# Attention core: VectorE alternates its reads of new scores with their maxima and with the low parts of old values

## The chip, the cores and the metric

The kernel runs on one core of one Trainium2 chip. The metric is the device time of one execution in microseconds. Three executions of the kernel before gave 3749.26, 3754.13 and 3757.56 us, so the median is 3754.13 us.

## The reference

Two blocks follow each other on 512 tokens of width 1024. Only two pieces of the second block are touched here, both attentions with a softmax:

```
def memory_cross_attention(q_mem, mem_n, w_mem_kv, q_gain, k_gain):
    ...
    s = jnp.einsum('bshe,bmhe->bhsm', q, k) * ATTN_SCALE
    p = jax.nn.softmax(s, axis=-1)
    out = jnp.einsum('bhsm,bmhe->bshe', p, v)

def dilated_group_attention(q, k, v, bias_table, window, dilation):
    ...
    s = jnp.einsum('brnqhe,brnkhe->brnhqk', qb, kk) * ATTN_SCALE + bias
    s = jnp.where(allowed[:, None], s, NEG_INF)
    mx = jnp.max(s, axis=-1, keepdims=True)
    p = jnp.exp(s - mx)
    den = jnp.sum(p, axis=-1)
    out = jnp.einsum('brnhqk,brnkhe->brnqhe', p, vv) / den
    lse = mx + jnp.log(den)
```

The first layer attends from 4 heads to 256 memory tokens. The second layer does the same and also has 12 dilated heads in three groups, whose outputs are weighted by a softmax over the groups' `lse`. The kernel takes the maximum and the sum over the three groups together.

## The kernel before

Everything else of the kernel (projections, experts, feed forward) is left as it is. Both attentions are built by one function, `attention` (L2411), which is called once behind the first layer's recurrent cell (the "first attention", with 4 heads) and once in the second layer (the "second attention", with 16 heads). It stands alone in a block of its own: before it and after it all engines meet.

The 512 tokens are four tiles of 128. The work is cut into units, one per tile and bunch of heads. The first attention has bunches of 2 and 2 heads, so 8 units (u0 to u7). The second has bunches of 6, 6 and 4, so 12 units (u0 to u11). The bunches of 6 hold two heads of each dilated group, whose scores are 128 to 512 wide depending on the tile; the bunch of 4 holds the memory heads, 256 wide.

Each engine walks the same software pipeline, an order written out by hand over an index i that runs from -1 to the number of units plus one:

- TensorE (`score`, `turn`, `product`): all scores of unit i+1 first, then for each head of unit i-2 the transposes of its weights and the product with the values of the head in front of it. There are four banks for scores, so a score waits until the score four places ahead of it has been read. A transposition waits for the weights and for ScalarE's copy of the transposition two places ahead. A product waits for that copy, and the first of a pair also for the low part of the pair two ahead (two banks for values).
- VectorE: `read` of every score of unit i+1 from its bank, with scale and bias; `weigh` of unit i-1 (sum, reciprocal, and one multiplication for each head); `low`, the low half of the values, one for each pair of heads of unit i-2, shifted by one pair; `tops` of unit i+1: a row maximum for each head, the maximum over groups, and the negated maximum that ScalarE's exponentials take.
- ScalarE: head by head `copy` of a transposition of unit i-2, `exp` of a head of unit i, and for each pair `values`, the high half, which `low` waits for. The first `exp` of a unit waits for its `tops`.

The order of VectorE's row of work is what the change touches (`tops` L2530 to L2540, `weigh` L2542, `low` L2554, and the loop L2562 to L2571):

```
for new in members(i + 1):
    read(new)
if 0 <= i - 1 < U:
    weigh(i - 1)
for old in members(i - 2):
    if old % 2 and old > 1:
        low(old // 2 - 1)
if i + 1 < U:
    tops(i + 1)
```

The helper `beside(i, j)` walks the heads of two units side by side. As units three apart are of the same bunch, unit i+1 and unit i-2 always have the same number of heads.

Of the kernel before, what the change touches and what calls it, by code (L numbers as in the profile page):

```python
# [27 lines left out]
AX = mybir.AxisListType.X  # L28
# [2382 lines left out]
def attention(m, heads, space, bunches):  # L2411
# [5 lines left out]
    nc = m.nc  # L2417
    H = len(heads)
    units = [(t, bunch) for t in range(TT) for bunch in bunches]
    U = len(units)  # L2420
    at = [0] + list(itertools.accumulate(len(bunch) for _, bunch in units))
    N = at[U]
    wide = lambda t, h: (heads[h].span(t)[1] - heads[h].span(t)[0]) * P
# [10 lines left out]
    top, negtop = space.take(4, W), space.take(4, W)  # L2434
    den, inv = space.take(4, W), space.take(4, W)
    s_done = Count(m, "att_scores_done", N)
    s_read = Count(m, "att_scores_read", N)
# [9 lines left out]
    def own(bunch):  # L2447
        return len({heads[h].group for h in bunch})
# [6 lines left out]
    def scores(g):  # L2455
        t, h = sequence[g]
        return kept[t % 2][h][:, 0:wide(t, h)]

    def members(i):
        return range(at[i], at[i + 1]) if 0 <= i < U else range(0)  # L2460

    def beside(i, j):

        a, b = members(i), members(j)
        for k in range(max(len(a), len(b))):
            yield a[k] if k < len(a) else None, b[k] if k < len(b) else None

    with nc.Block() as block:
# [43 lines left out]
        @block.vector  # L2512
        def _(dve):
            order = m.vector_order

            def read(g):
                t, h = sequence[g]
                src = m.bank[g % 4][:, 0:wide(t, h)]
                dve.wait_ge(s_done.sem, s_done.base + g + 1)
                if t >= 2:  # L2520

                    dve.wait_ge(turned.sem, turned.base + g - 2 * H + 1)
                if heads[h].bias is None:
                    ins = nc.vector.tensor_scalar(scores(g), src, heads[h].scale(t), None, ALU.mult)
                else:
                    ins = nc.vector.scalar_tensor_tensor(out=scores(g), in0=src, scalar=heads[h].scale(t), in1=heads[h].bias(t),
                                                         op0=ALU.mult, op1=ALU.add)
                ins.then_inc(s_read.sem, 1)

            def tops(i):  # L2530
                tp, ng = top[:, i % 4, :], negtop[:, i % 4, :]
                bunch = units[i][1]
                n, G = len(bunch), own(bunch)
                dve.wait_ge(s_read.sem, s_read.base + at[i + 1])
                for k in range(n):
                    ins = nc.vector.reduce_max(tp[:, k:k + 1], scores(at[i] + k), AX)
                order.step(dve, ins)
                for k in range(G, n, G):
                    order.step(dve, nc.vector.tensor_tensor(tp[:, 0:G], tp[:, 0:G], tp[:, k:k + G], ALU.max))
                nc.vector.tensor_scalar(ng[:, 0:G], tp[:, 0:G], -1.0, None, ALU.mult).then_inc(top_ready.sem, 1)  # L2540

            def weigh(i):  # L2542
                dn, iv = den[:, i % 4, :], inv[:, i % 4, :]
                bunch = units[i][1]
                n, G = len(bunch), own(bunch)
                dve.wait_ge(exp_done.sem, exp_done.base + i + 1)
                for k in range(G, n, G):
                    order.step(dve, nc.vector.tensor_tensor(dn[:, 0:G], dn[:, 0:G], dn[:, k:k + G], ALU.add))
                order.step(dve, nc.vector.reciprocal(iv[:, 0:G], dn[:, 0:G]))
                for k in range(n):  # L2550
                    w = scores(at[i] + k)
                    nc.vector.tensor_scalar(w, w, iv[:, k % G:k % G + 1], None, ALU.mult).then_inc(p_ready.sem, 1)

            def low(pair):  # L2554
                t, h = sequence[2 * pair]
                place = slice(t * P, (t + 1) * P)
                dve.wait_ge(v_high.sem, v_high.base + pair + 1)
                nc.vector.tensor_tensor(m.n_lo[:, heads[h].chunk, place], m.bank[6 + pair % 2][:, 0:P],
                                        m.n_hi[:, heads[h].chunk, place].bitcast(FP), ALU.subtract)\
                  .then_inc(v_read.sem, 1)  # L2560

            for i in range(-1, U + 2):  # L2562
                for new in members(i + 1):
                    read(new)
                if 0 <= i - 1 < U:
                    weigh(i - 1)
                for old in members(i - 2):
                    if old % 2 and old > 1:
                        low(old // 2 - 1)
                if i + 1 < U:  # L2570
                    tops(i + 1)  # L2571
            low(N // 2 - 1)

# [948 lines left out]
```

## Time and profile before

| | us |
|---|---|
| median of three executions | 3754.13 |
| the profiled execution, whole | 3765.82 |
| its span, first to last instruction | 3763.7 |
| first attention (2298 to 2328) | 30 |
| second attention (3222 to 3356) | 134 |
| TensorE busy in the span | 3595.0 (96%) |
| VectorE busy in the span | 2147.1 (57%) |

The profiled execution lies 11.7 us above the median and 8.3 us above the slowest of the three. The two attentions together are 164 us of the span, 4.4%. As they stand in blocks of their own, what they take longer or shorter is added to or taken from the whole. In them TensorE is busy for 135.36 us, VectorE for 106.85 and ScalarE for 82.12, so no engine is full and the waits between them set the length.

### The profile page before, as it was taken

Reading aid. Unit: us, or ns where it says so; the run is one execution under the profiler, and the core shown is the slowest. Engines: PE = TensorE matmul, PEld = TensorE weight load, DVE = VectorE, ACT = ScalarE, POOL = GpSimd, SP = SyncE. Lnnn points to the kernel's source line nnn. Section 1 sums busy time; section 2 is a strip of 40 time slices with the busy share of each in tenths; the row PEclk is TensorE's granted clock in tenths of the full one; section 3 lists DMA queues with packets and bytes.
Section 4 is the critical chain, followed back from the end, with each engine's and each line's share of the span. In section 5 each row is a group of like instructions: output and inputs, shape, how many; then the busy total and the mean of one; then the engine's idle time right before and its main releaser. Section 6 shows DMA issues by size and latency. Waiting matters only on the chain. (4 is left out here: it accounts for less than half of the span.)

```text
span 3763.7 us, 50380 instructions
## 1 busy us (share of the span) xinstructions
PE 3595.0 (96%) x17260; PEld 3060.1 (81%) x17260; DVE 2147.1 (57%) x3425; ACT 1415.9 (38%) x2561; POOL 1926.4 (51%) x1466
## 2 busy tenths in 40 slices
PE   7988999999989989999999998999999999899999
PEld 5746899898989989897888775888878888568887
DVE  5875499785799977765332636533253332554330
ACT  2342455574333334344332434322232222443222
POOL 0453477445778867764554432555445544025454
PEclk9999999999999999999999998999999999789999
DMA  4202254467999988952233210223322233012223
GB/s 182 73 17 84 97 167 161 145 220 257 366 365 402 387 311 341 349 204 89 95 96 98 99 58 28 95 95 96 99 84 96 99 94 130 12 35 95 100 91 94
DMA packets 170409, 565.16 MB, mean 150 GB/s; under 512 B 15121, under 2 KB 55185, under 8 KB 152756
## 3 DMA queue, kind: packets, MB, share of 16 engines
q1 hardware_dynamic: 151860, 429.52, 33.4%
q0 software_dynamic: 18432, 134.23, 9.0%
q8 instruction: 56, 0.92, 0.1%
q14 instruction: 61, 0.50, 0.0%
HBM read 516.23 MB, written 47.45 MB: 150 GB/s over the span
## 5 line engine op out<-in xcount | busy, mean ns | idle before, releaser
L294 POOL TENSOR_TENSOR weight_low<-weight_ring,weight_high 128x512 fp32r<-128x512 f32 x1264 | 1733.6, 1394 | 1691.8 <-ACT weight_high L266 1440.9
L308 PE MATMUL banks<-normed_high,weight_high 128*128 128x512 f32 (+1 forms) x2528 | 950.3, 376 | 27.6 <-DVE normed_low L917 8.8
L309 PE MATMUL banks<-normed_low,weight_high 128*128 128x512 f32 (+1 forms) x2528 | 939.9, 372 | 0.0
L266 ACT ACTIVATE weight_high<-weight_ring 128x512 fp32r<-128x512 f32 x632 | 398.5, 630 | 1352.2 <-PE banks L315 1290.2
L315 PE MATMUL banks<-normed_high,weight_low 128*128 128x512 f32 (+1 forms) x2528 | 573.9, 368 | 8.5 <-POOL weight_low L294 8.2
L308 PEld LDWEIGHTS banks<-normed_high,weight_high 128*128 128x128 f32 x2528 | 484.3, 192 | 98.4 <-issue 25.0
L309 PEld LDWEIGHTS banks<-normed_low,weight_high 128*128 128x128 f32 x2528 | 483.8, 191 | 61.4 <-issue 2.3
L315 PEld LDWEIGHTS banks<-normed_high,weight_low 128*128 128x128 f32 x2528 | 461.9, 188 | 71.0 <-POOL weight_low L294 12.0
L268 ACT ACTIVATE weight_high<-weight_ring 128x512 fp32r<-128x512 f32 (+1 forms) x632 | 389.4, 616 | 87.1 <-PE banks L315 78.1
L2094 DVE TENSOR_TENSOR square<-square,banks 128x512 f32<-128x512 f32 x88 | 60.5, 688 | 402.0 <-PE banks L315 398.9
L308 PE MATMUL banks<-parked_high,weight_high 128*128 128x384 f32 x768 | 258.6, 337 | 21.8 <-DVE parked_low L1628 17.9
L309 PE MATMUL banks<-parked_low,weight_high 128*128 128x384 f32 x768 | 257.4, 335 | 0.0
L2116 DVE SCALAR_TENSOR_TENSOR residual<-banks,residual 128x512 f32<-128x512 f32 x32 | 22.1, 692 | 362.9 <-PE banks L315 362.9
L308 PE MATMUL banks<-hidden_high,weight_high 128*128 128x512 f32 x576 | 224.1, 389 | 0.0
L309 PE MATMUL banks<-hidden_low,weight_high 128*128 128x512 f32 x576 | 224.1, 389 | 0.0
L1570 DVE SCALAR_TENSOR_TENSOR picked_rows<-picked_rows,banks 128x1024 f32<-128x1024 f32 x128 | 155.6, 1216 | 62.6 <-DMA picked_rows<-in_expert_rows,picked_experts 62.1
L308 PE MATMUL banks<-middle_high,weight_high 128*128 128x512 f32 x448 | 177.9, 397 | 1.7 <-DVE middle_low L525 1.7
L309 PE MATMUL banks<-middle_low,weight_high 128*128 128x512 f32 x448 | 174.4, 389 | 0.0
L308 PEld LDWEIGHTS banks<-parked_high,weight_high 128*128 128x128 f32 x768 | 144.9, 189 | 24.9 <-DVE parked_low L1628 19.5
L1576 DVE SCALAR_TENSOR_TENSOR banks<-picked_rows,picked_weight,banks 128x1024 f32<-128x1024 f32 x128 | 164.1, 1282 | 0.0
L1559 POOL DMA_INDIRECT picked_rows<-in_expert_rows,picked_experts x128 | 134.7, 1052 | 43.6 <-DVE banks L1576 26.5
L315 PE MATMUL banks<-parked_high,weight_low 128*128 128x384 f32 x768 | 153.2, 341 | 0.0
(373 smaller groups left out, 5556.9 us busy)
## 6 DMA issues: line engine op xcount, KB each, us to landing
weight_ring<-in_experts SPq DMA_DIRECT2D x256, 512.0 KB, 6.7
weight_ring<-in_ffn_gate SPq DMA_DIRECT2D x88, 512.0 KB, 3.2
weight_ring<-in_ffn_up SPq DMA_DIRECT2D x88, 512.0 KB, 3.2
weight_ring<-in_ffn_down SPq DMA_DIRECT2D x64, 512.0 KB, 3.5
expert_gates<-spread_space SPq DMA_DIRECT2D x6, 4096.0 KB, 13.3
parked_space<-expert_gates SPq DMA_DIRECT2D x24, 768.0 KB, 10.1
parked_space<-parked_activations SPq DMA_DIRECT2D x20, 768.0 KB, 12.4
weight_ring<-in_a_w_in SPq DMA_DIRECT2D x28, 512.0 KB, 3.2
```

The lines of the kernel that those rows point to most:

```text
L266: m.nc.scalar.activation(m.w_hi[:, s % PARTS, 0:HALF], m.ring[:, s, 0:HALF], ACT.Copy).then_inc(m.half_high, 1)
L268: m.nc.scalar.activation(m.w_hi[:, s % PARTS, HALF:width], m.ring[:, s, HALF:width], ACT.Copy).then_inc(m.high, 1)
L294: m.nc.gpsimd.tensor_tensor(m.w_lo[:, s % PARTS, at], m.ring[:, s, at], m.w_hi[:, s % PARTS, at].bitcast(FP), ALU.subtract).then_inc(done, 1)
L308: m.nc.tensor.matmul(out, w_hi, hi(c), start=(first and c == 0), stop=False)
L309: m.nc.tensor.matmul(out, w_hi, lo(c), start=False, stop=False)
L315: ins = m.nc.tensor.matmul(out, w_lo, hi(c), start=False, stop=(last and c == chunks - 1))
L1559: m.nc.gpsimd.indirect_dma_start(picked.rows[:, k % ROWS, :], None, io["expert_rows"], bass.IndirectOffsetOnAxis(ap=picked.expert[:, k:k + ...
L1570: m.nc.vector.scalar_tensor_tensor(out=halves[:, 0], in0=halves[:, 0], scalar=1.0, in1=picked.token, op0=ALU.mult, op1=ALU.mult, accum_out ...
L1576: m.nc.vector.scalar_tensor_tensor(out=picked.total, in0=halves[:, 1], scalar=picked.weight[:, k:k + 1], in1=picked.total, op0=ALU.mult, o ...
L2094: nc.vector.tensor_tensor(tile, tile, m.bank[2 * v + 1][:, :], ALU.mult).then_inc(product.sem, 1)
L2116: ins = nc.vector.scalar_tensor_tensor(out=x, in0=m.bank[c % 4][:, :], scalar=0.5, in1=x, op0=ALU.mult, op1=ALU.add)
```

## The change

It moves instructions on VectorE alone; it adds and removes none that computes. The maximum of a head no longer stands in a batch at the end of a turn but behind the read of the head after it; only the last one stays at the end. The low parts are taken between the reads, one behind every second read, and `weigh` goes to the middle of the turn. Each maximum gets a wait on its own engine's read.

```
+            def own_top(i, g):
+                k = g - at[i]
+                dve.wait_ge(s_read.sem, s_read.base + g + 1)
+                return nc.vector.reduce_max(top[:, i % 4, k:k + 1], scores(g), AX)
+
             def tops(i):
                 tp, ng = top[:, i % 4, :], negtop[:, i % 4, :]
                 bunch = units[i][1]
                 n, G = len(bunch), own(bunch)
-                dve.wait_ge(s_read.sem, s_read.base + at[i + 1])
-                for k in range(n):
-                    ins = nc.vector.reduce_max(tp[:, k:k + 1], scores(at[i] + k), AX)
-                order.step(dve, ins)
+                order.step(dve, own_top(i, at[i + 1] - 1))
...
             for i in range(-1, U + 2):
-                for new in members(i + 1):
-                    read(new)
-                if 0 <= i - 1 < U:
+                steps = list(beside(i + 1, i - 2))
+                for k, (new, old) in enumerate(steps):
+                    if new is not None:
+                        read(new)
+                        if new > at[i + 1]:
+                            own_top(i + 1, new - 1)
+                    if old and old % 2 and old > 1:
+                        low(old // 2 - 1)
+                    if k == len(steps) // 2:
+                        weigh(i - 1)
+                if not steps:
                     weigh(i - 1)
-                for old in members(i - 2):
-                    if old % 2 and old > 1:
-                        low(old // 2 - 1)
-                if i + 1 < U:
+                if 0 <= i + 1 < U:
                     tops(i + 1)
             low(N // 2 - 1)
```

In these rows `mlstm_space` is the memory of the first attention and `dilated_space` that of the second: scores, weights and small columns all lie in it. `banks` are TensorE's results, `normed_low` the low part. VectorE, a turn in the middle of the first attention, before:

```order
L2524 TENSOR_SCALAR mlstm_space<-banks 128x256 x2
L2549 RECIPROCAL mlstm_space<-mlstm_space 128x2
L2552 TENSOR_SCALAR mlstm_space<-mlstm_space 128x256 x2
L2558 TENSOR_TENSOR normed_low<-banks,normed_high 128x128
L2536 TENSOR_REDUCE mlstm_space<-mlstm_space 128x1 x2
L2540 TENSOR_SCALAR mlstm_space<-mlstm_space 128x2
```

Two reads, then the weighing (reciprocal and two multiplications), the low part, and two maxima with the negation. The same turn on VectorE in the changed kernel:

```order
L2524 TENSOR_SCALAR mlstm_space<-banks 128x256 x2
L2533 TENSOR_REDUCE mlstm_space<-mlstm_space 128x1
L2562 TENSOR_TENSOR normed_low<-banks,normed_high 128x128
L2553 RECIPROCAL mlstm_space<-mlstm_space 128x2
L2556 TENSOR_SCALAR mlstm_space<-mlstm_space 128x256 x2
L2533 TENSOR_REDUCE mlstm_space<-mlstm_space 128x1
L2542 TENSOR_SCALAR mlstm_space<-mlstm_space 128x2
```

The weighing has moved from in front of the low part to behind it, and one of the two maxima has moved up. VectorE, the turn of the second attention that reads unit 6, before:

```order
L2526 SCALAR_TENSOR_TENSOR dilated_space<-banks,dilated_space 128x256 x2
L2526 SCALAR_TENSOR_TENSOR dilated_space<-banks,dilated_space 128x384 x4
L2548 TENSOR_TENSOR dilated_space<-dilated_space 128x2 x2
L2549 RECIPROCAL dilated_space<-dilated_space 128x2
L2552 TENSOR_SCALAR dilated_space<-dilated_space 128x256 x6
L2558 TENSOR_TENSOR normed_low<-banks,normed_high 128x128 x3
L2536 TENSOR_REDUCE dilated_space<-dilated_space 128x1 x6
L2539 TENSOR_TENSOR dilated_space<-dilated_space 128x2 x2
L2540 TENSOR_SCALAR dilated_space<-dilated_space 128x2
```

And the first two thirds of that turn in the changed kernel, up to the fifth read:

```order
L2526 SCALAR_TENSOR_TENSOR dilated_space<-banks,dilated_space 128x256 x2
L2533 TENSOR_REDUCE dilated_space<-dilated_space 128x1
L2562 TENSOR_TENSOR normed_low<-banks,normed_high 128x128
L2526 SCALAR_TENSOR_TENSOR dilated_space<-banks,dilated_space 128x384
L2533 TENSOR_REDUCE dilated_space<-dilated_space 128x1
L2526 SCALAR_TENSOR_TENSOR dilated_space<-banks,dilated_space 128x384
L2533 TENSOR_REDUCE dilated_space<-dilated_space 128x1
L2562 TENSOR_TENSOR normed_low<-banks,normed_high 128x128
L2552 TENSOR_TENSOR dilated_space<-dilated_space 128x2 x2
L2553 RECIPROCAL dilated_space<-dilated_space 128x2
L2556 TENSOR_SCALAR dilated_space<-dilated_space 128x256 x6
L2526 SCALAR_TENSOR_TENSOR dilated_space<-banks,dilated_space 128x384
```

The first low part now stands behind two reads and one maximum, where it stood behind six reads and the weighing; four reads, five maxima, two low parts and the weighing now stand behind it.

## Rows read from the trace of the kernel before

**Rows 1.** Windows over both attentions: busy us (instructions), granted clock (PEclk), DMA share, GB/s.

```profile
2298.00:2328.00 30.00, 26.10 (x129) 15.80 (x129) 20.66 (x74) 17.17 (x58) 0.30 (x1) 0.76 0.00 1
3222.00:3356.00 134.00, 109.26 (x550) 68.42 (x551) 86.19 (x282) 64.95 (x227) 0.62 (x1) 0.77 0.00 1
```

**Rows 2.** Waits of the second attention: waiter, releaser, us in total, times, longest.

```profile
DVE normed_low L2558 <- ACT normed_high L2594: 41.0, 24, 3.6
PE banks L2490 <- DVE dilated_space L2526: 10.3, 5, 2.8
...
PE banks L2481 <- DVE normed_low L2558: 6.8, 4, 2.4
```

**Rows 3.** Timeline, first attention: start, us, engine, line, operation, [idle <-releaser].

```profile
2314.91 0.29 DVE L2558 TENSOR_TENSOR normed_low<-banks,normed_high 128x128 fp32r<-128x128 f32 x1 [0.87 <-ACT normed_high L2594]
...
2319.34 0.36 ACT L2589 ACTIVATE mlstm_space<-banks 128x256 f32<-128x256 f32 x1
2319.38 0.15 DVE L2549 RECIPROCAL mlstm_space<-mlstm_space 128x2 f32<-128x2 f32 x1
2319.57 0.62 DVE L2552 TENSOR_SCALAR mlstm_space<-mlstm_space 128x256 f32<-128x256 f32 x2
...
2319.98 0.44 PE L2499 MATMUL banks<-constants,mlstm_space 128*128 128x128 f32 x2 [0.53 <-DVE mlstm_space L2552]
...
2320.09 0.26 ACT L2594 ACTIVATE normed_high<-banks 128x128 fp32r<-128x128 f32 x1
...
2320.39 0.29 DVE L2558 TENSOR_TENSOR normed_low<-banks,normed_high 128x128 fp32r<-128x128 f32 x1 [0.20 <-ACT normed_high L2594]
2320.45 0.38 ACT L2589 ACTIVATE mlstm_space<-banks 128x256 f32<-128x256 f32 x1
...
2320.93 0.44 PE L2499 MATMUL banks<-constants,mlstm_space 128*128 128x128 f32 x2
...
2324.11 0.44 PE L2499 MATMUL banks<-constants,mlstm_space 128*128 128x128 f32 x2
...
2326.97 0.29 DVE L2558 TENSOR_TENSOR normed_low<-banks,normed_high 128x128 fp32r<-128x128 f32 x1 [0.56 <-ACT normed_high L2594]
```

**Rows 4.** Timeline, second attention, the turn that reads unit 6 and the next start.

```profile
3263.15 3.06 DVE L2526 SCALAR_TENSOR_TENSOR dilated_space<-banks,dilated_space 128x256 f32<-128x256 f32 x6
...
3267.20 0.27 ACT L2594 ACTIVATE normed_high<-banks 128x128 fp32r<-128x128 f32 x1
...
3268.29 0.28 DVE L2558 TENSOR_TENSOR normed_low<-banks,normed_high 128x128 fp32r<-128x128 f32 x1
...
3271.49 2.57 DVE L2536 TENSOR_REDUCE dilated_space<-dilated_space 128x1 f32<-128x256 f32 x6
...
3274.56 1.93 DVE L2526 SCALAR_TENSOR_TENSOR dilated_space<-banks,dilated_space 128x256 f32<-128x256 f32 x4
```

**Rows 5.** Timeline, second attention, the turn that reads unit 10 and the next start.

```profile
3310.18 3.51 DVE L2526 SCALAR_TENSOR_TENSOR dilated_space<-banks,dilated_space 128x256 f32<-128x256 f32 x6
...
3313.81 1.14 DVE L2552 TENSOR_SCALAR dilated_space<-dilated_space 128x256 f32<-128x256 f32 x4
...
3318.53 0.27 ACT L2594 ACTIVATE normed_high<-banks 128x128 fp32r<-128x128 f32 x1
...
3321.57 3.11 DVE L2536 TENSOR_REDUCE dilated_space<-dilated_space 128x1 f32<-128x256 f32 x6
...
3325.19 1.66 DVE L2524 TENSOR_SCALAR dilated_space<-banks,dilated_space 128x256 f32<-128x256 f32 x4
```

**Rows 6.** Windows at a gap of TensorE in the second attention, columns as in rows 1.

```profile
3272.00:3277.00 5.00, 2.41 (x8) 0.89 (x4) 4.60 (x13) 0.00 (x0) 0.00 (x0) 0.78 0.00 0
3277.00:3282.00 5.00, 5.00 (x20) 3.11 (x20) 2.44 (x8) 2.78 (x10) 0.00 (x0) 0.54 0.00 0
```

**Rows 7.** Timeline of TensorE, first attention: two transpositions at the lower clock.

```profile
2308.05 0.69 PE L2499 MATMUL banks<-constants,mlstm_space 128*128 128x128 f32 x2
...
2309.71 0.69 PE L2499 MATMUL banks<-constants,mlstm_space 128*128 128x128 f32 x2
```

More of the change, by code:

```diff
@@ L2542, in weigh @@
             def weigh(i):
+                if not 0 <= i < U:
+                    return
                 dn, iv = den[:, i % 4, :], inv[:, i % 4, :]
```

## The prediction

> **What bounds the kernel now.** I read the busy times by window first. Outside the two attentions nothing is moved, so the question is only 30 us and 134 us of the span [rows 1]. In both TensorE is busy for 82 to 87% and VectorE for 64 to 69%; neither is full, and waits decide. So the waits came next [rows 2]. In the second attention VectorE idles 41.0 us for ScalarE's high half of the values, always ahead of a low part. TensorE idles 10.3 us for reads of scores, and 6.8 us for low parts. The first two are the two sides of one loop. VectorE takes the maxima of unit i+1 in one batch after its last low part; TensorE by then has done its transpositions and four scores, and waits for the next read, which stands behind the batch. The timeline then shows a turn in detail, for the first attention [rows 3] and the second [rows 4, 5].
>
> **The change, part by part.** No computing instruction is added or removed, and TensorE's and ScalarE's orders are the same, so only the places of VectorE's waits count.
>
> The 80 maxima each have a wait of their own on the read one place ahead; 64 of these waits are new. That read has ended when its follower has, so I take them at nothing. What no row shows is the pitch of a read followed by a maximum. A batch of six reads takes 3.06 us, 0.51 each [rows 4]; if alternation added or saved 0.08 us per instruction (on the 2.57 us of six maxima [rows 4], 0.43 each, that is a fifth), the ten alternating instructions of a turn would give 0.8 us, in some six turns that VectorE sets 4.8 us either way. I take zero, and keep both ends.
>
> First attention (2 heads a unit). Before, the turns that are not held up by TensorE are 2.74 us long: two of them lie between the low parts at 2314.91 and 2320.39 [rows 3]. Weighing stands ahead of the low part and is hidden in the wait for it. After the change the low part comes first, and weighing behind it is waited for by the transposition. That makes a new loop, each step read from rows 3: low part to reciprocal 0.20 (a low part ends some 0.09 after the next starts); reciprocal to multiplication 0.19 (2319.38, 2319.57); multiplication to first transposition 0.41 (2319.98); to the second 0.95 (2320.93); transposition to copy 0.47 (2319.98, 2320.45); copy over exponential to high half 0.75 (2319.34, 2320.09); high half to low part 0.30 (2320.39). Sum 3.27 us, against 2.74. The first low part that suits this is that at 2314.91; those before it are alike in both orders, as there is no low part yet or TensorE is late. Three loops on, the low part of turn 7 falls at 2314.91 + 3 x 3.27 = 2324.72. The end is worse, since the two last weighings wait for a low part too, where they stood ahead of all waits. Weighing of u6 lets its transposition start at 2324.72 + 0.80 = 2325.52; second transposition +0.95, copy +0.47, high half +0.27, low part +0.30: 2327.51; then weighing of u7 and its transposition at 2328.31. Before, that stood at 2324.11, and from there to the end (2326.97 + 0.29) only TensorE and ScalarE are at work. So the first attention becomes 4.2 us longer. Bounds: 2.6 us if the three loops stayed at 2.74 and only the end grew (3 x 0.53 = 1.6 less); 7.5 if TensorE falls to its lower clock in the new waits, where the pitch of two transpositions is 1.66 instead of 0.95 and each takes 0.69 instead of 0.44 [rows 7, 3].
>
> Second attention (6, 6, 4 heads). Here the batch's price falls, but VectorE now stops early in the turn. Turn of rows 4, before: start 3263.15, next start 3274.56, 11.41 us. VectorE's work in it: reads and weighing 5.14 (to 3268.29), three low parts 0.6, maxima and what follows 3.07 (3271.49 to 3274.56), together 8.8. In the new order two reads and one maximum, 1.3 us, precede the first low part, and the high half for it comes at 3267.20, so the low part is possible 4.35 us after the start. Its wait for the transpositions used to be filled with six reads and the weighing, 5.14 us. Now 7.5 us of work stand behind it: 4.35 + 7.5 = 11.85 us, 0.45 longer. Five maxima that left the end (2.1 us) come back as idle time earlier. The second low part's value is there before VectorE gets to it.
>
> Turn of rows 5, before 15.01 us (3310.18 to 3325.19). It weighs only four heads (1.14 us) and its maxima are dearer (3.11). The second low part, possible at 3318.53 + 0.30, is 8.65 us after the start; then low part 0.2, weighing 1.35, two reads and two maxima 2.4 (512 wide), low part 0.2, last maximum and its followers 1.05: 13.85 us, 1.15 shorter. By the same walk the eight turns that read u3 to u10 change by +0.3, -0.7, +1.0, +0.5, -0.5, -0.3, -1.1 and -1.1 us, -1.9 together. Turns before them are full on VectorE in both orders. Of the 6.8 us that TensorE waits for low parts [rows 2] most goes, since these now come ahead of the weighing; but it then waits at the reads behind them, so in the middle this gives nothing. Only at the last of the four, where no scores follow, it gives some 0.6 us. The part behind that is TensorE's alone. Sum -2.5 us; bounds -7 (the pitch at its lower end) and +6 (pitch and the lower clock).
>
> Sum: +4.2 - 2.5 = +1.7 us. On the profiled execution that is 3765.8 + 1.7 = 3767.5; this one lies 11.7 above the median of three, and carried over to the median the forecast is 3754.1 + 1.7 = 3755.8 us. A measurement of this kernel can tell about 0.2%, 7.5 us, so this is no change that can be measured.
>
> **Rivals.**
> Faster: the batch's end decides and the early stop doesn't. Then the waits of TensorE for reads (10.3 us) and low parts (6.8 us) [rows 2] mostly go, 17 us, less the 4.2 of the first attention: 3741. The condition is that the first low part finds its value ready. For it speaks that VectorE is idle for a third of the stretch; against it that the high half of rows 4 comes 4.35 us after the start whatever VectorE does, as it hangs on two scores, two transpositions and two copies. The Trainium skill, Perfetto Trace Analysis, section Optimizing Scalar/DVE Operations, says that where VectorE is not full but causes bubbles elsewhere, breaking work up lets things be done sooner; by that rule this is the outcome. The trace agrees on the bubbles, not on the reason.
>
> Slower: TensorE's clock. In the second attention the granted clock falls after a gap: TensorE was busy 2.41 of 5 us, and in the next 5 us, fully busy, it had 0.54 of full speed, near the lower of its two levels, 1.2 GHz [rows 6]. The new order cuts such a gap into several short ones, as scores 3 and 4 of the next unit now wait for reads one at a time. If that keeps the clock at the lower level through the turns that have the higher one now, each transposition with its product costs 0.7 us more (1.66 less 0.95 [rows 7, 3]): two ahead of the first low part in seven turns of the second attention, 10 us, and five loops of the first, 3.5 us. With the sum above that is 3769. It decides from some ten such pairs on. Against it: TensorE's work between waits stays the same, and the long gap at the end of a turn does not grow by much. The Trainium skill, TensorE: Matmul & The Clock Gate, section A second HAM failure mode: psum-queue depth-cycling, says that frequent short idles between groups of matmuls make the clock swing between both levels; by it this rival would be likelier than I put it.
>
> That the change doesn't do what it says: the scheduler is none, the order is written out, so this is excluded by the instruction rows.
>
> **How the numbers follow.** Forecast (both terms as above, anything from -7 to +7 us) 0.72; faster rival, in part or whole, 0.10; slower rival, or a first attention at its upper bound together with dearer alternation, 0.18. So faster by over 0.2% 0.10, within 0.2% 0.72, slower 0.18. The range takes the forecast's bounds and reaches to the slower rival: 3746 to 3768; the faster rival's full size and the slower one's end are left out.
>
> **What would show it.** In the first attention: lows 3.3 us apart instead of 2.74, transpositions waiting for the multiplication on every turn, and the end 4 us later. In the second: VectorE's idle time ahead of the low parts stays near 41 us but moves to the first or second low part of a turn; TensorE's wait for low parts nearly goes, its wait for reads stays; the turn of u6 about 0.5 us longer and that of u10 about 1 us shorter. It is wrong if the second attention changes by more than 7 us, if the granted clock of either differs by over 0.1, or if a maximum behind a read takes over 0.1 us longer than in its batch.

## The result, and the profile after

The changed kernel takes 3770.57 us, the median of 20 executions (3760.81 to 3786.36). The kernel before, timed beside it, takes 3762.14 (3748.13 to 3770.86). The ratio is 1.0027, with a 95% interval of 1.0014 to 1.0039: 5 to 15 us slower, where the forecast was +1.7 us and a time of 3755.8.

The profiled execution of the changed kernel took 3761.72 us and its span is 3759.6, which is shorter than the 3763.7 of before. That has nothing to do with the change: TensorE reaches the first score of the first attention at 2293.56 us here and at 2298.91 before, through work that is the same in both. In five profiles of the two kernels this start lies anywhere from 2286.37 to 2308.54. From the end of the first attention to the start of the second it is 895.2 to 895.7 us in all of them, and 408.1 from the end of the second to the end of the span. So I read the change from the two attentions alone, each from its first score to the next stage's first matmul. In this pair of profiles the first became 34.69 us (29.00 before) and the second 128.00 (132.42). The second pair has 33.29 (27.37) and 135.84 (132.89). One profile can't tell how the second changed; the experiments do.

The windows over both attentions after the change (columns as in [rows 1]):

```profile
2293.00:2329.00 36.00, 28.82 (x131) 17.37 (x132) 20.15 (x73) 17.87 (x59) 0.96 (x1) 0.74 0.00 1
3223.00:3352.00 129.00, 115.76 (x550) 69.83 (x551) 84.22 (x280) 64.48 (x227) 0.73 (x1) 0.79 0.00 1
```

VectorE does the same work as in [rows 1], 84 us in the second attention (86 there), and the granted clock is within 0.02 of what it was there. TensorE is busy for longer in the second attention, 115.76 us for 109.26, with the same 550 instructions; the part on why the prediction was wrong comes back to that.

The first attention's timeline (start, us, engine, line, operation, idle before). L2562 is the low part, L2553 the reciprocal, L2556 the multiplication of the weighing:

```profile
2310.71 0.29 DVE L2562 TENSOR_TENSOR normed_low<-banks,normed_high 128x128 fp32r<-128x128 f32 x1 [1.95 <-ACT normed_high L2603]
...
2314.24 0.29 DVE L2562 TENSOR_TENSOR normed_low<-banks,normed_high 128x128 fp32r<-128x128 f32 x1 [0.98 <-ACT normed_high L2603]
...
2317.53 0.29 DVE L2562 TENSOR_TENSOR normed_low<-banks,normed_high 128x128 fp32r<-128x128 f32 x1 [0.76 <-ACT normed_high L2603]
2317.74 0.15 DVE L2553 RECIPROCAL mlstm_space<-mlstm_space 128x2 f32<-128x2 f32 x1
2317.93 0.62 DVE L2556 TENSOR_SCALAR mlstm_space<-mlstm_space 128x256 f32<-128x256 f32 x2
...
2318.34 0.44 PE L2499 MATMUL banks<-constants,mlstm_space 128*128 128x128 f32 x2 [1.33 <-DVE mlstm_space L2556]
...
2320.83 0.29 DVE L2562 TENSOR_TENSOR normed_low<-banks,normed_high 128x128 fp32r<-128x128 f32 x1 [1.75 <-ACT normed_high L2603]
...
2321.64 0.44 PE L2499 MATMUL banks<-constants,mlstm_space 128*128 128x128 f32 x2 [1.33 <-DVE mlstm_space L2556]
...
2323.65 0.29 DVE L2562 TENSOR_TENSOR normed_low<-banks,normed_high 128x128 fp32r<-128x128 f32 x1 [1.80 <-ACT normed_high L2603]
...
2324.46 0.44 PE L2499 MATMUL banks<-constants,mlstm_space 128*128 128x128 f32 x2 [0.85 <-DVE mlstm_space L2556]
```

VectorE waits for ScalarE's high half, does the low part and only then the weighing, and TensorE's transposition waits 0.85 to 1.33 us for that weighing. Each transposition leads to the next high half, so the three engines stand in one ring. Its length is the distance between two low parts: 3.29 and 3.30 us, 2.74 in [rows 3].

The waits of the second attention (waiter, releaser, us in total, times, longest), to be read beside [rows 2]:

```profile
DVE normed_low L2562 <- ACT normed_high L2603: 40.4, 19, 5.6
...
PE banks L2490 <- DVE dilated_space L2526: 6.2, 10, 1.2
...
PE banks L2490 <- DVE dilated_space L2524: 2.4, 2, 1.3
...
PE banks L2481 <- DVE normed_low L2562: 1.5, 1, 1.5
```

TensorE's wait for low parts went from 6.8 to 1.5 us and the one for these reads (L2526) from 10.3 to 6.2, ten short ones for five long ones. VectorE's wait for the high half kept its size, 40.4 for 41.0. Its longest piece is 5.6 us now, in the turn of u10, for 3.6 before, and what stands behind such a piece is new. VectorE's timeline in the turn that reads unit 6 shows this with a piece of 3.06 us, to be read beside [rows 4] (L2526 read, L2533 maximum, L2552 to L2556 weighing):

```profile
3264.32 0.96 DVE L2526 SCALAR_TENSOR_TENSOR dilated_space<-banks,dilated_space 128x256 f32<-128x256 f32 x2
3265.20 0.41 DVE L2533 TENSOR_REDUCE dilated_space<-dilated_space 128x1 f32<-128x256 f32 x1
3268.67 0.29 DVE L2562 TENSOR_TENSOR normed_low<-banks,normed_high 128x128 fp32r<-128x128 f32 x1 [3.06 <-ACT normed_high L2603]
3268.88 0.61 DVE L2526 SCALAR_TENSOR_TENSOR dilated_space<-banks,dilated_space 128x384 f32<-128x384 f32 x1
3269.40 0.41 DVE L2533 TENSOR_REDUCE dilated_space<-dilated_space 128x1 f32<-128x256 f32 x1
3269.73 0.61 DVE L2526 SCALAR_TENSOR_TENSOR dilated_space<-banks,dilated_space 128x384 f32<-128x384 f32 x1
3270.25 0.54 DVE L2533 TENSOR_REDUCE dilated_space<-dilated_space 128x1 f32<-128x384 f32 x1
3270.71 0.28 DVE L2562 TENSOR_TENSOR normed_low<-banks,normed_high 128x128 fp32r<-128x128 f32 x1
3270.91 0.35 DVE L2552 TENSOR_TENSOR dilated_space<-dilated_space 128x2 f32<-128x2 f32 x2
3271.29 0.17 DVE L2553 RECIPROCAL dilated_space<-dilated_space 128x2 f32<-128x2 f32 x1
3271.49 1.67 DVE L2556 TENSOR_SCALAR dilated_space<-dilated_space 128x256 f32<-128x256 f32 x6
3273.07 0.61 DVE L2526 SCALAR_TENSOR_TENSOR dilated_space<-banks,dilated_space 128x384 f32<-128x384 f32 x1
...
3276.29 0.88 DVE L2526 SCALAR_TENSOR_TENSOR dilated_space<-banks,dilated_space 128x256 f32<-128x256 f32 x2
```

Two reads and a maximum, then 3.06 us of nothing, and from 3268.67 on 7.6 us of work without a gap, the 2.16 of weighing among it. The turn is 11.97 us, against 11.41 before and 11.85 predicted. The rows also show the pitch that no row of before could: the 384-wide reads at 3268.88 and 3269.73 are followed after 0.52 us each, the 256-wide maximum at 3269.40 after 0.33, and the 384-wide one at 3270.25 after 0.46. A turn's batch in [rows 4] has 0.51 for a read of this mixture and 0.43 for a maximum. Alternating costs nothing and saves nothing.

### The profile page after: what moved, and what is told of

Read it like the earlier page. It is cut to its first block and busy times, and to the rows that moved or that the text cites. A ratio compares the mean times of both kernels' runs of the same rounds, so it can differ in the third digit from the quotient of the medians.

```text
span 3759.6 us, 50380 instructions
## 1 busy us (share of the span) xinstructions
PE 3598.0 (96%) x17260; PEld 3060.4 (81%) x17260; DVE 2152.4 (57%) x3425; ACT 1415.6 (38%) x2561; POOL 1919.6 (51%) x1466
## 5 line engine op out<-in xcount | busy, mean ns | idle before, releaser
L308 PE MATMUL banks<-parked_high,weight_high 128*128 128x384 f32 x768 | 260.3, 339 | 22.7 <-DVE parked_low L1628 15.2
```

Source lines behind the costliest of these rows:

```text
L308: m.nc.tensor.matmul(out, w_hi, hi(c), start=(first and c == 0), stop=False)
```

## The experiments

**Six passes and second profiles.** One profile has one pass through each attention, and the two attentions are 4% of the span. So in both kernels I let each attention run six times in a row. The difference of the two kernels' times is then six times what the change does, and each profile has six passes to compare.

```
+    for _ in range(6):
+        space.at = values_at
         attention(m, memory_heads(...), space, [[0, 1], [2, 3]])
...
+    kept_at = space.at
+    for _ in range(6):
+        space.at = kept_at
         attention(m, heads, space, bunches)
```

> The kernel before with each of the two attentions run six times in a row (same inputs, same output). It gives six samples of either attention in one execution. Expected near 3762 + 5 x 161 = 4570 us by the spans of the profile (29 and 132 us), with the samples of one attention within 2 us of each other if its length does not depend on the phase of TensorE's clock. If it does (clock theory), the samples spread by 5 us or more and go with the granted clock of their stretch.

> The changed kernel with each attention run six times. Forecast theory: first attention 4 us longer, second 2 to 4 us shorter than in before_x6, so the whole differs from before_x6 by 6 x 1.5 = 9 us. Clock theory: the first attention 4 us longer, the second in part of its samples longer by 5 to 10 us at a lower granted clock, so the whole is 6 x 8 = 48 us above before_x6. Theory of a cost outside the attentions (code, the stage behind them): the difference does not grow with the repeats, some 7 + 9 = 16 us, and shows between the last low part and the next stage.

> The kernel before as it is, a second profiled execution. Forecast theory: 29.0 and 132.4 us again. Clock theory: a spread of several us here too, so that one pair of profiles can't give the difference.

> The changed kernel as it is, a second profiled execution. Forecast theory: both attentions as in the first profile (34.7 and 128.0 us from TensorE's first score to the next stage's first matmul). Clock theory: the second attention differs by several us, with its granted clock.

Measured: 4549.45 us before (4538.95 to 4559.5) and 4583.5 after (4578.97 to 4592.32). The 34 us between them are 5.7 per pass. The difference grows with the repeats, so a cost outside the attentions, which was to make some 16 us in all, is not the explanation; 34 us is neither the 9 of the forecast theory nor the 48 of the clock theory. The second profiled executions took 3759.67 us before and 3761.4 after. The passes of the profiles, in us:

```
first attention,  before six-fold:  30.54  27.51  27.48  27.48  30.04  27.90
first attention,  after six-fold:   32.97  33.18  32.44  32.30  32.45  32.68
second attention, before six-fold: 129.52 131.64 126.83 130.76 128.68 131.25
second attention, after six-fold:  132.87 129.92 131.18 132.85 131.96 131.52
```

The first attention's passes in the two orders don't overlap in length; the second's do. Passes of the second differ by several us though their instructions are the same, by 4.8 in the order of before, which is close to the 5 us that the clock theory named as its sign. Why they do is looked at below.

**The new order in one attention alone.** A flag keeps the order of before in the other attention; each attention runs six times.

```
+    mixed = len(units[0][1]) == 2      # first_only; != 2 in second_only
...
+                if mixed:
                     steps = list(beside(i + 1, i - 2))
                     ...
+                else:
+                    for new in members(i + 1):
+                        read(new)
+                    weigh(i - 1)
+                    ...
```

> Both attentions six times. The new order of VectorE in the first attention only; the second keeps the order of before. Theory A (the loss is the first attention's 4.7 us and 1.3 of the second): six times 4.7 above the kernel before six-fold, 4549 + 28 = 4577 us; first attention 32.4 to 33.3 us, second 127 to 133. Theory B (the prediction's sizes: +4.2 and -2.5): 4549 + 25 = 4575 us, so this kernel tells the theories apart only together with the next one. Theory C (the two influence each other through the clock that the first leaves behind): second attention outside 127 to 133.

> Both attentions six times. The new order of VectorE in the second attention only; the first keeps the order of before. Theory A (the second loses 1.3 us): 4549 + 8 = 4557 us, second attention 131 to 132 in the mean of six. Theory B (the prediction's -2.5): 4549 - 15 = 4534 us, second attention 128. The first stays at 27.5 us in both.

Measured: 4585.09 us (4578.39 to 4591.23) with the new order in the first attention, 4556.56 (4550.55 to 4566.99) with it in the second. Against the 4549.45 of before that is 5.9 us a pass for the first attention and 1.2 for the second; against the 4583.5 of the whole change the same two runs leave 4.5 for the first and -0.3 for the second. What they give for the second is no more than the runs' spread. The passes agree. In all six-fold profiles the first attention takes 32.7 us in the new order and 27.9 in the old (means of 12 each), +4.8. In single passes it is 34.00 (3) and 28.19 (2), +5.8. The second takes 131.48 in the new order (15 passes, from 128.00 to 135.84) and 131.36 in the old (14 passes, from 126.83 to 133.34). So nearly all of the loss lies in the first attention, and the second neither gains nor loses a measurable amount: 0.1 us by the passes, -0.3 to 1.2 by the times. Theory C, that the first attention acts on the second through the clock, stays open: with the new order in the first attention alone, the second takes 132.5 us in the mean and 133.1 to 133.4 in three passes, in the six-fold kernel before 129.8, and its order is the same in both.

**Why one stage differs from pass to pass.** The turn that reads unit 7, in the order of before, is 14.16 us in the profile from which I predicted, and 11.5 in three of the 14 passes. (In this part and in the table of turns further down, a turn goes from the negation that ends one unit's maxima to the one that ends the next's.) The windows of this turn in the kernel before and in a pass of its six-fold form (columns as in [rows 1]):

```profile
3274.49:3288.65 14.16, 13.03 (x62) 7.82 (x62) 8.06 (x24) 6.32 (x22) 0.00 (x0) 0.76 0.00 0
```

```profile
3401.59:3413.06 11.47, 10.32 (x62) 6.35 (x62) 7.98 (x24) 6.21 (x22) 0.00 (x0) 1.00 0.00 1
```

And the turn that reads unit 9, in the new order, in the changed kernel and in its second profiled execution:

```profile
3295.38:3308.81 13.43, 11.47 (x59) 6.23 (x58) 9.95 (x27) 5.18 (x17) 0.00 (x0) 0.98 0.01 2
```

```profile
3290.68:3306.68 16.00, 14.25 (x59) 7.55 (x58) 10.04 (x28) 5.17 (x17) 0.00 (x0) 0.79 0.01 2
```

In each pair the instructions are the same, VectorE and ScalarE are equally busy, and TensorE's idle time is the same too (1.13 and 1.15, 1.96 and 1.75 us). The whole difference of 2.7 and 2.6 us is in TensorE's busy time, at a granted clock of 0.76 and 0.79 instead of 1.00 and 0.98. In the old order the turn of u9 takes 15.2 to 15.6 us in every pass; in the new one it takes 13.4 in five of the 15, 14.7 in one and 15.9 to 16.2 in nine. In that turn the new order is faster than the old at 0.98 and slower at 0.79.

**The parts of the change, one at a time.** The change has two parts: maxima among the reads, and low parts ahead of the weighing. Each is taken alone, and a third kernel has both but keeps the weighing in front. All are six-fold.

```
 # max_only: reads and maxima in turns; then weighing; then low parts
+for new in members(i + 1):
+    read(new)
+    if new > at[i + 1]:
+        own_top(i + 1, new - 1)
+weigh(i - 1)
+for old in members(i - 2):
+    if old % 2 and old > 1:
+        low(old // 2 - 1)

 # low_only: as the change, but the maxima in a batch at the turn's end
-        if new > at[i + 1]:
-            own_top(i + 1, new - 1)

 # weigh_first: as the change, with the weighing ahead of the first low part
+    if k == 1:
+        weigh(i - 1)
     if old and old % 2 and old > 1:
         low(old // 2 - 1)
-    if k == len(steps) // 2:
-        weigh(i - 1)
```

> Both attentions run six times. All reads of a turn alternate with the maxima, then the weighing, then the low parts as in the kernel before. Theory A (a low part at the head of VectorE's queue holds up the weighing behind it; the alternating maxima by themselves only take work from a turn's end): the first attention stays at the 27.5 us of before or is 0.3 to 0.5 us shorter, since its loop of 2.74 us does not contain the low part any more than before; the second is 4 to 10 us shorter than the 130.5 of before, the six-head turns by 1.7 to 2.6 us each, so the six repeats together take about 4505 us against 4549. Theory B (the alternation itself costs: each read stands behind a maximum, so TensorE's banks come free later and in pieces): the second attention is 0 to 3 us longer than before, and the whole 4550 to 4570.

> Both attentions run six times. Reads, low parts and weighing in the new order, the maxima in one batch at the end as before. Theory A: the first attention is 32.5 to 33.5 us (27.5 before), as in the changed kernel, and the second 135 to 143 (130.5 before, 131.8 changed), since the early low part's cost stays and what the maxima give is taken away; the whole about 4549 + 6 x (5.3 + 8) = 4629 us. Theory B: the first attention 32.5 as well, but the second 127 to 130, and the whole at 4560 to 4580, under the changed kernel's 4583.

> Both attentions run six times. As the changed kernel, but the weighing stands ahead of the first low part of a turn instead of behind half of the reads. Theory A: the first attention is back at 27.2 to 27.7 us, and the second at 121 to 127: the turn that reads u6 has its weighing (2.16 us) in the wait for the first low part and takes about 4.35 + 7.5 - 2.16 = 9.7 us against 11.4 before; TensorE's wait for low parts stays small; the whole 4500 to 4520 us, faster than both. Theory B: the first attention 27.5, the second as in the changed kernel, 130 to 133, the whole about 4555.

Measured, in us (means of the six passes of each profile; for the first two lines of the 12 six-fold passes in the first attention and of all passes named above in the second):

```
                       six-fold   per pass    first       second
                         time     vs before   attention   attention
order of before        4549.45        -         27.9       131.4
the change             4583.5       +5.7        32.7       131.5
maxima alone           4526.39      -3.8        27.2       126.3
low parts alone        4660.18     +18.5        33.2       143.6
weighing first         4442.65     -17.8        27.8       112.7
```

In direction theory A holds and theory B falls. The maxima among the reads gain 4 to 5 us in the second attention by themselves. The low parts ahead of the weighing lose 12 there and some 5 in the first attention. The two don't simply add up: -5.1 and +12.2 would make +7.1 us in the second attention, and the change has +0.1. Where the low parts stand early, the maxima among the reads are worth 12.1 us (143.6 less 131.5), since without them a whole batch follows behind the late weighing. Theory A's sizes were missed in all three. The maxima alone were to bring 4505 us and to shorten each six-head turn by 1.7 to 2.6; from first read to first read these turns changed by anything from -2.5 to +0.3. The low parts alone were to bring 4629 us and a second attention of 135 to 143. The weighing put back in front gives 4.9 in the first attention and 18.8 in the second, well above the 5 to 11 us that theory A's forecast for the second comes to, and the whole lies 57 us below the 4500 to 4520 forecast. In this round, on another chip, the kernel before took 3761.88 us, against 3762.04 in the first round.

Where these 18.8 us come from, turn by turn (means over 15 passes of the change and 7 of the last kernel, each named by the unit that it reads):

```
                   u3     u4    u5     u6     u7    u8     u9    u10   u11   rest
the change       10.55  10.63  7.26  12.32  13.60  6.48  15.09  15.08  6.74  21.78
weighing first    8.79   9.06  6.03   9.82  10.54  5.91  11.57  11.28  6.18  21.90
```

VectorE's timeline in the turn of u6 in the kernel with the weighing first:

```profile
3253.67 0.96 DVE L2526 SCALAR_TENSOR_TENSOR dilated_space<-banks,dilated_space 128x256 f32<-128x256 f32 x2
3254.54 0.41 DVE L2533 TENSOR_REDUCE dilated_space<-dilated_space 128x1 f32<-128x256 f32 x1
3254.87 0.34 DVE L2552 TENSOR_TENSOR dilated_space<-dilated_space 128x2 f32<-128x2 f32 x2
3255.25 0.17 DVE L2553 RECIPROCAL dilated_space<-dilated_space 128x2 f32<-128x2 f32 x1
3255.45 1.67 DVE L2556 TENSOR_SCALAR dilated_space<-dilated_space 128x256 f32<-128x256 f32 x6
3258.01 0.29 DVE L2562 TENSOR_TENSOR normed_low<-banks,normed_high 128x128 fp32r<-128x128 f32 x1 [0.90 <-ACT normed_high L2603]
3258.22 0.61 DVE L2526 SCALAR_TENSOR_TENSOR dilated_space<-banks,dilated_space 128x384 f32<-128x384 f32 x1
...
3263.47 0.88 DVE L2526 SCALAR_TENSOR_TENSOR dilated_space<-banks,dilated_space 128x256 f32<-128x256 f32 x2
```

The first low part starts 4.34 us after the turn, as in the change (4.35). In between stands the weighing instead of 2.16 us of idle time: 0.90 is left of 3.06. Behind it 5.5 us of work remain instead of 7.6, and the turn is 9.80 us, where theory A expected 9.7. The turns of u3 and u4 of the single-pass profiles show the effect of the order alone, since the granted clock is 0.50 in them in both kernels: 10.55 and 8.79 us for u3, 10.63 and 9.91 for u4. In later turns the clock is up as well (1.00 for 0.92 in the turn of u6, 1.00 for 0.79 in that of u10), and no run holds the clock fixed there. TensorE's records allow an estimate. Its transpositions and products are the same instructions in both kernels and are busy for 78.5 us in a pass of the change and for 70.7 with the weighing first (means over the same passes), so some 8 of the 18.8 us go with the clock. Of the rest, 8.7 lie in the scores (40.8 and 32.1) and 2.1 in TensorE's idle time (13.4 and 11.3).

The waits of this kernel's second attention, in its single-pass profile, and the windows of both attentions:

```profile
DVE normed_low L2562 <- ACT normed_high L2603: 26.8, 17, 3.1
...
PE banks L2481 <- DVE normed_low L2562: 3.7, 3, 1.9
PE banks L2490 <- DVE dilated_space L2526: 3.4, 4, 1.2
```

```profile
2294.00:2322.00 28.00, 25.36 (x128) 15.54 (x128) 19.88 (x72) 16.91 (x58) 0.01 (x1) 0.78 0.00 1
3217.00:3332.00 115.00, 103.74 (x550) 65.96 (x551) 84.17 (x280) 64.33 (x227) 0.58 (x1) 0.84 0.00 1
```

VectorE's idle time ahead of the low parts, 41.0 in [rows 2] and 40.4 in the change, is 26.8. From first score to the next stage the second attention of this profile takes 114.21 us; in the single-pass profile of the maxima alone it is 129.39.

**The single-pass kernels, timed.** The kernel with the weighing first, the one with the maxima alone, and the change once more, on one chip.

> The changed kernel with the weighing moved ahead of the first low part of a turn; each attention runs once. By the six-fold run the first attention is 27.3 us (33.7 in the changed kernel, 29.0 before) and the second 112.7 (131.8 and 130.5). Theory A (the place of the weighing decides): 18 to 19 us faster than the kernel before, ratio 0.995, and about 25 us faster than the changed kernel. If what the repeats show is not carried over to a single pass (rival), the ratio is 0.998 to 1.000.

> The maxima's part alone, each attention once. By the six-fold run the second attention is 126.3 us against 130.5 before and the first as before: 4 to 5 us faster than before, ratio 0.9985 to 0.9990, too little for three rounds to tell from none with certainty. If the alternation costs when it stands alone (rival), the ratio is 1.000 or above.

> The changed kernel beside the two others on the same chip. If its loss is the 4.7 us of the first attention and 1.3 of the second found so far, 6.0 us or 0.16%; the ratio on record is 1.0027 (1.0014 to 1.0039), so between 1.0010 and 1.0035 is expected.

Measured: weighing first 3742.36 us (3732.57 to 3751.5), ratio to before 0.9949, 95% interval 0.9929 to 0.9968. Maxima alone 3759.44, ratio 0.9990 (0.9969 to 1.0011), as expected too little to tell. The change 3773.41, ratio 1.0029 (1.0011 to 1.0046), the same loss as the first time. So the kernel with the weighing first beats both, the one before by some 19 us and the changed one by 31.

## Why the prediction was wrong, step by step

**First attention, +4.2 us: the mechanism was right, but one ring was left out.** The ring of low part, weighing, transposition, copy and high half was forecast at 3.27 us and measures 3.29 and 3.30. The low part behind the last full ring was to come 2.79 us later and came after 2.82, with the transposition 0.81 behind each (0.80 forecast). What the sum lacked lies ahead of these rings, where I had put the turns down as alike in both orders. In the third pass of either six-fold profile, granted 0.79 over its first 16 us, the first two low parts lie 3.30 us apart in the new order (12.15 and 15.45 us behind the start) and 2.74 in the old (12.08 and 14.82). That is another ring, 0.56 us, and this pass is 5.0 longer as a whole (32.44 for 27.48). In repeated passes the loss is 4.8 in the mean.

The pair of single profiles shows 5.7, but not all of that is the order. The low part from which the three rings start stands 17.15 us behind the attention's start (2310.71 less 2293.56), and 16.00 before (2314.91 less 2298.91), and the first of the three rings is 3.53. The first pass of the six-fold kernel before, in the old order, has this low part at 17.08 and the same 3.53 behind it. Its granted clock is 0.50 over the first 16 us, as in the changed kernel's profile, where the profile of before has 0.58.

**Second attention, -2.5 us: this step failed.** It measures +0.1 by the passes and -0.3 to +1.2 by the times. From first read to first read, as the walk took them, the turns from u3 to u10 changed by +0.2, -0.7, +1.3, +0.9, -0.1, -0.2, +0.4 and -0.1 us (means over the passes). Up to u8 the walk was off by some 0.4 at most. It failed in three turns. For u9 and u10 it had gains of 1.1 each, which came out at +0.4 and -0.1. And u11, which it left out as unchanged, is 0.6 longer in every pass (6.83 for 6.26 us, from its first read to the end of its maxima). With the weighing first u11 is back at 6.26, so it is the weighing behind the low part that costs there.

The price that the walk had wrong in u9 and u10 is TensorE's time ahead of the low parts: I took it from one execution, as if it were fixed. In u9 the gain is there in the five passes granted 0.95 to 0.98 (13.4 us); in the nine of 15.9 to 16.2 the clock is 0.75 to 0.79. In u10 the second low part was to come 8.65 us behind the turn's first read and came after 9.60 in the changed kernel's profile (3318.49 less 3308.89). Windows from that first read to TensorE's first transposition, before and after, show where the 0.95 us between them comes from (columns as in [rows 1]):

```profile
3310.18:3312.16 1.98, 1.44 (x4) 0.59 (x4) 1.98 (x5) 0.00 (x0) 0.00 (x0) 1.00 0.00 0
```

```profile
3308.89:3311.82 2.93, 2.39 (x4) 0.89 (x4) 1.20 (x4) 0.00 (x0) 0.00 (x0) 0.50 0.00 0
```

The same four score instructions are granted 1.00 before and 0.50 after, and the transpositions on which the low parts hang start 0.95 us later in the turn. The turn is 14.95 us, where 13.85 was forecast.

The eight turns from u3 to u10 together give +1.7 instead of -1.9. Part of that is paid back at the end of the attention, where 1.9 us are gained and I had 0.6.

**The sum.** +1.7 was forecast; the passes give 4.9 to 5.9 us, the six-fold kernels 5.7, and the timed single-pass kernels +8.4 with an interval of 5 to 15 (+10.5 the second time). The 2.5 to 3.5 us between the +8.4 and the others lie within that interval, and nothing in the profiles outside the attentions accounts for them; I leave them open.

**Where the steps held.** VectorE's idle time ahead of the low parts stayed at its size (40.4 us). TensorE's wait for low parts nearly went, and the turn of u6 is 0.56 longer in the profiles compared (0.5 forecast; in two of the 15 passes it took 14.5 and 14.8 us). A maximum behind a read takes no longer than in its batch, and the new waits on VectorE's own reads (60 of the 80, as each of the 20 units had one before; I had written 64) show no cost.

**Where they didn't.** TensorE's wait for reads did not stay, it fell from 10.3 to 6.2 us on the row of L2526, and it gave nothing. TensorE's whole idle time in the second attention fell too, from 23.3 us (mean of the 14 passes in the old order) to 13.4 (15 passes). But its busy time rose from 108.1 to 118.1, and 9.3 of these 10 us lie in the scores. The windows of the scores' line alone, in the two profiles (TensorE, its weight loads, granted clock):

```profile
3223.00:3356.00 133.00, 31.93 (x128) 18.25 (x128) 0.77 0.00 1
```

```profile
3223.00:3352.00 129.00, 41.37 (x128) 21.41 (x128) 0.79 0.00 1
```

Two scores of 512 columns in u10 before, and two in u9 after, both at a granted clock of 1.00, show how the same work can take longer:

```profile
3310.72 1.51 PE L2490 MATMUL banks<-shared_space,dilated_space 64*128 64x512 f32 x4 [2.79 <-DVE dilated_space L2526]
```

```profile
3305.81 2.37 PE L2490 MATMUL banks<-shared_space,dilated_space 64*128 64x512 f32 x4 [0.87 <-DVE dilated_space L2526]
```

Before, VectorE reads without a break, the second score starts 0.39 us behind the first, and both are done in 1.51 us. After, VectorE takes a maximum between the two reads, the second score starts 1.25 us behind the first, when that has ended, and the two take 2.37. The maxima are not the cause by themselves. The scores' busy time per pass is 40.8 us in the change and 38.9 with the low parts alone, the two kernels that weigh behind a low part; it is 31.5 before, 32.3 with the maxima alone and 32.1 with the weighing first. So it goes with the late weighing that the scores run one by one, and in the change this takes up what TensorE no longer waits. Why it does was not tested; that the reads then come too late to run ahead of TensorE would fit.

**The faster rival** was rejected on the ground that the high half comes 4.35 us after the turn's start whatever VectorE does. In the turn of u6 that is so, in the change (4.35) and in the kernel with the weighing first (4.34) alike; in that of u10 the first low part came 6.82 us after the start, for 5.73 before. But I took from it that the wait had to be paid, where it can be filled: the kernel that puts 2.16 us of weighing into it gains 19 us, where the rival's sum had 13 (some 8 us of that go with the clock, by the estimate above). The Trainium skill, Perfetto Trace Analysis, section Optimizing Scalar/DVE Operations, says that where these engines are not full but cause bubbles on others, "breaking up instructions may allow work to be completed sooner". No instruction is split here, only batches of them. Read that way, the breaking up of the maxima agrees (-3.8 us a pass), and that of the low parts does not (+18.5). VectorE took its row in the written order in the timelines above, so a piece that is moved forward brings its wait along, and all behind it waits too: the third read of u6 is issued only behind the low part's 3.06 us.

**The slower rival** stood on the clock falling for the whole attention, and it did not: 0.79 after and 0.77 before in the profiles. But the same turn comes at 0.76 and at 1.00 with equal idle time, so the sensitivity that it names is real, and I had counted it as a rival's price where it belonged into the forecast's own spread. That the measured 3770.6 us lies beside this rival's 3769 is chance: 8 us of it are the next point.

**The time itself.** The forecast was carried over to a median of three, 3754.1; twenty executions of the same kernel have a median of 3762.1. That alone is 8 us of the 14.8 between 3755.8 and 3770.6, and no part of the change's effect; the other 6.7 are the effect, +8.4 for +1.7.

## What to carry to other kernels

When a step with a wait is moved forward on an engine that works in order, list what then stands behind the wait and look who waits for that; a wait that can't be shortened should have ready work in front of it. Alternating two kinds of work on one engine costs nothing by itself (the pitch was that of the batch), so judge such a change by the places of its waits alone, one kind at a time. Before counting a gain of one microsecond from a turn of one profile, look at the same turn in several passes.

## What the runs showed of the hardware that I had not expected

The same turn, with the same instructions and the same idle time of TensorE, takes 11.47 or 14.16 us according to whether it is granted 1.00 or 0.76 of full speed, and which of the two it gets differs from pass to pass of one program. For the whole second attention that is a range of 126.8 to 133.3 us in the order of before and of 128.0 to 135.8 in the new one, as large as the effects that were to be read. Repeated passes of a stage in one program show such a spread, where one profile can't. It is not there in every order: the kernel with the maxima alone repeated four of its six passes to 0.04 us (126.28 to 126.32) at 0.81.

Two scores of 512 columns, which use 64 rows each, took 1.51 us when they started 0.39 us apart and 2.37 when the second started behind the first's end, both at a granted clock of 1.00.
